# An attention and convolution layer on eight cores: no plain products before the first key tile, and search masks in two pieces instead of four

## The diff under test

The 14 products ahead of the first key tile are left out. The masks of the late tile, in every round, are written in two pieces of 1024 keys instead of four of 512, and the fold waits for two pieces and multiplies eight blocks of 128 keys behind each.

```diff
-IDLE_PRODUCTS = 14
+IDLE_PRODUCTS = 0
...
             def fold_tile(r):
 
-                for part in range(4):
-                    pe.wait_ge(tile_masked, 4 * r + part + 1)
-                    for i in range(4 * part, 4 * part + 4):
-                        ins = T.matmul(FOLDS[0], identB[:], junks[1].bitcast(BF16)[:, i * P:(i + 1) * P], start=(i == 0),
-                                       stop=(i == NT - 1))
+                for part in range(2):
+                    pe.wait_ge(tile_masked, 2 * r + part + 1)
+                    for i in range(KT):
+                        ins = T.matmul(FOLDS[0], identB[:], junks[1].bitcast(BF16)[:, (part * KT + i) * P:(part * KT + i + 1) * P],
+                                       start=(part == 0 and i == 0), stop=(part == 1 and i == KT - 1))
                 ins.then_inc(tile_folded, 1)
...
             def tile_mask(data, part, s1, s2, op0, op1):
-                keys = slice(part * QK, (part + 1) * QK)
+                keys = slice(part * KEYS[0], (part + 1) * KEYS[0])
                 V.tensor_scalar(junks[1].bitcast(BF16)[:, keys], data[:, keys], s1, s2, op0, op1).then_inc(tile_masked, 1)
...
# in search(), in masks_above() and ahead of the first round:
-                    for part in range(4):
+                    for part in range(2):
```

## The computation

```python
def block(ql, qi, wi, qpos):                 # attention, for 128 queries
    rel = relu(einsum("bqid,bsd->bqis", qi, k_idx))
    score = einsum("bqi,bqis->bqs", wi, rel)
    score = where(admissible, score, -inf)   # chunks of 64 keys, causal
    vals, idx = top_k(score, 256)            # 256 of up to 2048 keys
    c_sel = c[idx]
    logits = einsum("bqhc,bqkc->bqhk", ql, c_sel) * scale - slope * dist
    return einsum("bqhk,bqkc->bqhc", softmax(logits), c_sel)

h = rmsnorm(x, g_mix)
q, c_raw, q_idx, k_idx, w_idx, u_pool = split(h @ w_in)
x = x + concat(attention, pooling) @ w_o     # SEQ 2048, D_MODEL 1024
x = x + (silu(gate) * up) @ w_down           # conv of width 3 over rmsnorm(x) @ w_up, D_FF 2816
y = rmsnorm(x, g_final)
```

## Baseline

| | before |
|---|---|
| median of 3 runs | 543.2 us |
| profiled execution | 543.98 us |
| its span, slowest core | 542.2 us |
| spans of the 8 cores | 538.5 to 542.2 us |
| mean granted TensorE clock of the cores | 0.989 to 0.996 |
| TensorE (PE) busy | 515.4 us, 95% |
| VectorE (DVE) busy | 406.2 us, 75% |
| ScalarE (ACT) busy | 337.3 us, 62% |
| chain that ended last: TensorE, VectorE | 58%, 27% |

### Profiler output for the unedited kernel

How to read it: one execution, slowest core, us unless ns; L and a number is a source line. 1 busy time by engine, 2 the same in 40 slices (tenths; PEclk the granted TensorE clock), 3 DMA queues, 4 the chain that set the end, 5 groups by cost and what they waited for, 6 DMA issues and landing times.

```text
span 542.2 us, 9721 instructions; the slowest of 8 cores (538.5 to 542.2 us)
## 1 busy us (share of the span) xinstructions
PE 515.4 (95%) x3559; PEld 447.2 (82%) x3559; DVE 406.2 (75%) x1069; ACT 337.3 (62%) x652; POOL 82.3 (15%) x61
## 2 busy tenths in 40 slices
PE   6999899889989998999999999999999999999993
PEld 6999787566666666889998989999999999999991
DVE  2599968999999998973464545777777777777775
ACT  2575456869957779665578755565555656555553
POOL 1000043000000000190000001132322313133210
PEclk9999899999999999999899999999999999999998
DMA  8986023012111101000000306446556565555642
GB/s 229 322 263 189 1 77 117 1 40 79 40 39 40 40 1 40 1 1 1 0 2 5 114 5 200 144 140 224 161 189 194 176 205 168 192 168 188 199 146 78
DMA packets 18624, 59.92 MB, mean 111 GB/s; under 512 B 2832, under 2 KB 3856, under 8 KB 18448
## 3 DMA queue, kind: packets, MB, share of 16 engines
q1 hardware_dynamic: 18576, 59.30, 34.5%
HBM read 58.24 MB, written 1.05 MB: 109 GB/s over the span
## 4 chain that ended last, share of the span: by engine, by line
PE 58%; DVE 27%; issue 5%; ACT 4%; DMA 4%; SPq 1%; POOLq 0%; DVEq 0%; ACTq 0%
PE ps L620 10%; PE ps L621 10%; PE ps L622 10%; PE ps L1051 10%; DVE junk L1696 8%; PE ps L950 6%; DMA xraw<-in_x_keys 3%; PE ps L931 3%; PE ps L710 3%; DVE passed L1713 2%; DVE junk L1702 2%; DVE cnt L1766 1%; DVE xsqr L1515 1%; DMA wraw<-in_w_down 1%; PE ps L779 1%
## 5 line engine op out<-in xcount | busy, mean ns | idle before, releaser
L620 PE MATMUL ps<-h2H,wL 128*128 128x260 f32 x352 | 100.5, 285 | 0.0
L621 PE MATMUL ps<-h2L,wH 128*128 128x260 f32 x352 | 99.8, 283 | 0.0
L622 PE MATMUL ps<-h2H,wH 128*128 128x260 f32 x352 | 99.2, 282 | 0.0
L1094 ACT ACTIVATE wH<-wraw 128x1024 fp32r<-128x1024 f32 x74 | 77.1, 1052 | 16.1 <-PE ps L622 9.2
L575 POOL TENSOR_TENSOR wL<-wraw,wH 128x1024 fp32r<-128x1024 f32 x22 | 53.3, 2422 | 220.0 <-ACT wH L1094 220.0
L1484 DVE TENSOR_TENSOR wL<-wraw,wH 128x1024 fp32r<-128x1024 f32 x52 | 66.6, 1280 | 21.0 <-ACT wH L1094 21.0
L620 PEld LDWEIGHTS ps<-h2H,wL 128*128 128x128 f32 x352 | 66.2, 188 | 1.1 <-POOL wL L575 0.2
L621 PEld LDWEIGHTS ps<-h2L,wH 128*128 128x128 f32 x352 | 66.1, 188 | 0.8
L622 PEld LDWEIGHTS ps<-h2H,wH 128*128 128x128 f32 x352 | 66.4, 189 | 0.0
L822 PEld LDWEIGHTS ps<-junk,identB 128*128 128x128 bf16 x544 | 30.7, 97 | 25.1 <-DVE junk L1696 14.4
L822 PE MATMUL ps<-junk,identB 128*128 128x128 bf16 x544 | 45.9, 222 | 3.8 <-DVE junk L1696 3.5
(11 more groups left out here) (365 smaller groups left out, 1148.8 us busy)
## 6 DMA issues: line engine op xcount, KB each, us to landing
wraw<-in_w_up SPq DMA_DIRECT2D x44, 512.0 KB, 4.4
wraw<-in_w_down SPq DMA_DIRECT2D x22, 512.0 KB, 3.7
xraw<-in_x_keys SPq DMA_DIRECT2D x16, 512.0 KB, 10.4
wraw<-in_w_in SPq DMA_DIRECT2D x12, 512.0 KB, 3.4
wraw<-in_w_o SPq DMA_DIRECT2D x8, 512.0 KB, 3.6
xq<-in_xq SPq DMA_DIRECT2D x1, 1168.0 KB, 15.3
y<-yo SPq DMA_DIRECT2D x4, 256.0 KB, 2.1
wckR<-in_w_ck SPq DMA_DIRECT2D x2, 384.0 KB, 6.2
```

Of the source, the lines that this page charges most:

```text
L620: T.matmul(out, aL, bH, start=start, stop=False)
L621: T.matmul(out, aH, bL, start=False, stop=False)
L622: return T.matmul(out, aH, bH, start=False, stop=stop)
L1094: A.activation(part_hi(u), raw(u), ACT.Copy).then_inc(w_hi, 1)
```

## Forecast, written ahead of the run

The search was taken as bound by VectorE from bit to bit, TensorE's fold nearly as late. Terms of +1.6 (high), -1.5 (low), +0.3 (three rounds) and +0.3 us (start) gave +0.7 on 543.2: 543.9 us, range 541.8 to 546.4.

## Timing with the edit

The edit saved 1.4% of the run time.

| | before | after |
|---|---|---|
| ratio of the executions without the low clock, 95% interval | 1 | 0.986 [0.984, 0.988] |
| executions without the low clock | fastest 542.9 us | 535.72, 536.08, 537.41 us |
| median of all 20 executions | 544.35 us | 546.7 us |
| from the last score step (L1672) to the end of the search (L1837), core 6 | 94.91 us | 86.06 us |

The ratio and the median point in opposite directions because in 17 of the 20 executions after the change two to six cores had a mean granted clock of 0.89 to 0.95 instead of 0.985 or more, and the ratio compares executions without that. By it the kernel became 1.4% faster, about 535.6 us, where I had forecast 543.9 us and a range of 541.8 to 546.4 us.

What follows compares the result with a forecast made beforehand.

Steps and rivals of the forecast that it cites:

- I take the part that grows with the keys as about 0.27 us per 512 (an estimate), so two pieces of 1024 should take about 1.27 us: VectorE's masks in a search round: two pieces of 1024 keys should take 0.11 us less than the 1.38 us of four.
- After the last piece eight products are left instead of four ... 0.22 us later after its mask: TensorE's fold in the search: at 0.055 us per further product it ends 0.11 us later in the round.
- The count is read 0.12 us after the fold: The 15 high rounds of the search: with the count following the later fold, each costs about 0.1 us.
- In the low rounds the count is read 2.16 us after the masks began: Low rounds of the search: VectorE has more in between, so shorter masks win about 0.1 us in each of 15.
- +1.6 us (high): Forecast sum for the 15 high rounds of the search, a loss of about 0.1 us each from the later fold.
- -1.5 us (low): Forecast sum for 15 low rounds of the search, a gain of about 0.1 us each until the later fold binds.
- +0.3 us (the rest): Forecast sum for the three search rounds with nothing in between, a loss of 0.1 us each.
- the first key tiles now run slowly for some microseconds and end 1 to 2.6 us late: Key stage start, if the removed 5.31 us of products had warmed TensorE; its 2.07 us wait absorbs most, +0.3 us kept.
- The rival, 550.8 us: Key stage passes on 2.6 us, low rounds gain nothing, 34 folds end 0.15 us later (5 us); slower by over 2%: 0.02.

## Review

### Why the prediction was wrong

**The measured outcome and its cause.** The change makes the kernel 1.4% faster (ratio 0.986, interval 0.984 to 0.988), and the cause is the time that VectorE needs for the late tile's masks: two instructions of 1024 keys take 1.00 us, four of 512 took 1.38. That time lies on the path of the 31 bit rounds, which fell from 2.52 us (high half) and 2.66 us (low half) to 2.29 us, all but the last of the high half. The search became 8.85 us shorter on a core (94.91 to 86.06 us). With the masks alone in two pieces and the plain products kept, the kernel took 536.62 us, against 544.12 us for the kernel before, and the same search 86.20 us; with the plain products alone gone the kernel did not move (ratio 0.9992, interval 0.997 to 1.0014).

**The step that failed: "I take the part that grows with the keys as about 0.27 us per 512 (an estimate), so two pieces of 1024 should take about 1.27 us".** It was 0.137 us per 512: one mask of 512 keys took 407 ns, of 1024 keys 544 ns, of 2048 keys 812 ns, a fixed 273 ns and 0.26 ns for each key. 0.27 us per 512 is the rate of the one mask that reads f32 scores (420, 690 and 1227 ns). The other 33 sets of masks read 16-bit halves of the scores and write bf16, at twice that rate. So two thirds of a 512-key mask was fixed cost, and halving the number of masks was worth 0.38 us a round, not 0.11. The Trainium skill, in "VectorE: DVE Perf Modes", section "The perf-mode tier table (the rule you actually need)", gives `tensor_scalar` a rate twice as high for bf16 in SBUF as for fp32, 693 against 1227 ns for 2048 elements. The traces with 2048 keys in one mask agree: the f32 mask took 1227 ns, and the 16-bit masks show the double rate with a larger fixed part (812 ns; 745 to 754 ns where one operand fewer is read per row). An estimate by that rule, half the f32 slope of (1227 - 420) / 3 = 269 ns, puts 512 further 16-bit keys at 0.135 us; measured were 0.137 us.

The trace of the kernel before could have shown it. All of its large masks had one size, so that this row gave no slope, but another comparison of 16-bit keys ran at two sizes. The lines give the busy time in us, the mean ns of one, and the idle time before:

```profile
L1801 DVE TENSOR_SCALAR hi<-scB,turn_up 128x2048 int16<-128x2048 int16 x1 | 1.3, 1281 | 0.0
...
L1812 DVE TENSOR_SCALAR hi<-hi,upper 128x2048 int16<-128x2048 int16 x1 | 0.7, 745 | 0.0
...
L1812 DVE TENSOR_SCALAR hi<-hi,upper 128x1024 int16<-128x1024 int16 x1 | 0.5, 486 | 0.0
```

The two sizes of L1812 differ by 259 ns for 1024 keys, 0.13 us per 512. L1801 is a trap: it also has 16-bit operands, but it reads every second 16-bit value of the scores, and against the 0.41 us of a mask of 512 it would give 0.29 us per 512.

**"After the last piece eight products are left instead of four ... 0.22 us later after its mask".** Right. After the last mask of a high round the fold ended 0.68 us later in the changed kernel, 0.45 us before. With four masks and only the fold regrouped to two strings, the count of a high round was read 2.09 us after the masks began instead of 1.95, a high round took 2.67 us and the kernel 0.37% longer. With all sixteen products behind one mask, VectorE waited 0.51 us for them in a high round and the kernel fell back to 0.998 of the time before. In the high rounds of the changed kernel the count does wait for the fold, as forecast: it starts 0.04 us after the fold's end and 0.22 us after the start of VectorE's instruction ahead of it, where that took 0.06 to 0.08 us before.

**"The count is read 0.12 us after the fold".** Too long. That gap was taken from a round in which VectorE's own instructions held the count back; where the fold is last, the count starts 0.04 us after its end. This is 0.08 us in each round and the smaller part of the miss.

**"In the low rounds the count is read 2.16 us after the masks began".** The row was of one of the three low rounds with an extra small VectorE instruction; the others read it at about 2.09. There are 16 low rounds, where the forecast counted 15. The order of things was right: low rounds gain more (0.37 us) than high rounds (0.23 us), since VectorE had more between mask and count there. Measured from count to count on core 6, in place of +1.6 us (high) stand -2.8 us, in place of -1.5 us (low) -5.6 us, and in place of +0.3 us (the rest) -0.5 us up to the end of the search. The high rounds gained 0.47 us less than 14 intervals of 0.235 us would give, because in the last of them VectorE waited 0.58 us for ScalarE, which counts the early tile; before the change it did not wait there. That path was in no term of the forecast.

**The plain products: "the first key tiles now run slowly for some microseconds and end 1 to 2.6 us late", +0.3 us kept.** The mechanism was right, the lateness too large, and no price can be measured; the interval of 0.997 to 1.0014 does not exclude 0.3 us either. On the slowest core without the products the first half of a key tile took 2.90 us instead of 1.57, and the first two tiles ended at 15.37 us instead of 14.57 with the products. The last token sums were issued at 59.67 and 59.33 us, both after a wait of 2.1 us for VectorE, which sets the end of that stage. This is the "warm-up" of the Trainium skill, "TensorE: Matmul & The Clock Gate", section "Part 1: The HAM clock gate (the "warmup" mystery)", by which TensorE starts at 1.2 GHz and goes to 2.4 GHz once it has been busy; the ratio of 2.90 to 1.57 us, 1.85, is near that of the two clocks.

**The rival, 550.8 us by lost time in the key stage and later folds.** Neither half came. The key stage took in the slow start, and the last fold of a round ended earlier, 1.68 instead of 1.83 us after the masks began in a high round, since the masks did.

**What stays open.** A core gains 8.85 us in the search and the kernel 1.4%, which is 7.6 us of 544. At a like granted clock more of it arrives: cores at 0.991 spanned 541.2 to 542.0 us before and 532.2 us with the masks in two pieces and the products in place. Cores of one execution end several us apart (528.8 to 533.9 us there) and differ in their granted clock, 0.998 to 0.988; why one core's clock dips and another's doesn't was not tried.

Nor was it shown why the changed kernel had a low clock on some cores so often that its median of all 20 executions is 546.7 us. With the products left out this came in 17 of those 20 and in 5 of 12 with the masks in four pieces; with the products in place it came in 6 of 26 of the kernel before, in 1 of 4 with two pieces, in 1 of 10 with one piece and in none of 7 with the folds regrouped. The counts point to the missing products, which the ratio above would not show, but the 20 were taken apart from the others and 4 are few, so that this cause is not shown.

### What to carry to other kernels

Before pricing a split, find the slope of the instruction at its own element types and layout: look for a like instruction at two sizes, as the comparison of 1024 and 2048 keys here, or say that one size gives no slope, and carry both rates as rivals. A VectorE mask of 512 16-bit elements was two thirds fixed cost, so fewer and larger pieces pay as long as the consumer's tail behind the last piece stays short. The best of the sizes tried was in the middle: 4, 2 and 1 pieces gave high rounds of 2.52, 2.29 and 2.55 us. When one engine's part of a round gets shorter, look at who is next: here ScalarE's count of the early tile already costs 0.47 us at the end of the high half. Work that only warms up an engine is worth what the stage's last wait lets through, here nothing that the ratio shows; look at the median of all executions as well before it is taken out.

### What the runs showed of the hardware

VectorE wrote a mask of 16-bit keys in 407, 544 and 812 ns for 512, 1024 and 2048 of them, and of f32 keys in 420, 690 and 1227 ns. An instruction on 2048 16-bit values side by side took 745 ns, and one that read every second 16-bit value 1281 ns; the first compares and the second multiplies, so that the layout as the cause is not isolated. Two masks of 1024 in a row started 0.46 us apart (1.00 less 0.544), four of 512 0.325 us apart.

The low clock came by pairs of cores, and not always by dies. In the profiled execution after the change, cores 4 and 5 showed a mean clock of 0.937 and 0.941, and cores 6 and 7 of the same die 0.997 and 0.991. In all 31 executions on record with a mean clock below 0.96 on some core, both cores of a pair (0 and 1, 2 and 3, 4 and 5, 6 and 7) were below it together. Stretches of core 0 in the profiled execution (busy time and count of TensorE, its weight loads, VectorE, ScalarE and GpSimd, then granted clock, DMA share, GB/s):

```profile
12.00:16.00 4.00, 4.00 (x27) 4.00 (x27) 3.51 (x8) 2.71 (x4) 0.00 (x0) 1.00 1.03 331
16.00:20.00 4.00, 4.00 (x23) 4.00 (x22) 2.13 (x6) 0.84 (x1) 0.00 (x0) 0.83 0.96 293
...
170.00:180.00 10.00, 9.87 (x95) 8.10 (x94) 9.11 (x40) 6.92 (x17) 0.00 (x0) 0.85 0.15 55
180.00:190.00 10.00, 9.53 (x103) 7.76 (x101) 9.54 (x43) 8.89 (x20) 0.00 (x0) 1.00 0.00 0
```

The clock fell soon after 16 us, in the key stage where TensorE is busy without a gap, stayed at 0.81 for some 160 us and came back before 180 us, in the search, where TensorE was busy for 9.87 us of 10.

The slow start without the products does not show in the granted clock of the profile. On the slowest core of the kernel with four pieces and no products the clock column reads 1.00 from 7 to 10 us, while eight records took 2.90 us there, against 1.57 us with the products. The durations show it, the clock column does not.
